# Storing an expert's output as two packed tiles instead of one tile of whole rows

## The chip, the cores and the metric

The kernel runs on one core of a Trainium2 chip. Its engines are TensorE (PE in the profile), VectorE (DVE), ScalarE (ACT), GpSimd (POOL) and SyncE (SP, which here only waits and issues DMA transfers); sixteen DMA engines move data between the chip's memory and the on-chip buffers. The metric is the device time of one execution in microseconds (us), as the median of several.

## The reference

One inference step of a model of two layers on 128 context tokens and 256 latent tokens, 384 in all, of width 1024, in float32. A layer is a block of four parallel token mixers (mLSTM, differential attention, gated linear attention, convolution) and then a mixture of experts. The change is in the experts:

```python
gl = h @ w_group_router                       # 4 groups, the best one is taken
el = h @ w_expert_router                      # 4 experts per group, the best two of it are taken
for gi in range(N_GROUPS):
    a = einsum('bsd,edf->bsef', h, w_e1[gi])  # 1024 -> 512
    b = einsum('bsd,edf->bsef', h, w_e3[gi])
    y = y + einsum('bsef,efd->bsd', silu(a) * b * w_all[:, :, gi, :, None], w_e2[gi])   # 512 -> 1024
x = x + g2 * y
```

## The kernel before

The sixteen experts (`NE`) of a layer are taken one after the other. Each expert e has room for `CAP` = 96 of the tokens that chose it, `BIG` = 64 and `SUB` = 32 of them handled apart. Their rows of 1024 numbers lie one expert after the other in a table in memory, `xs_d` (called `expert_in_rows` in the profile), into which GpSimd scatters them by indirect transfers. A second table, `ys_d` (`expert_out_rows`), takes the results.

For expert e, TensorE does in this order: `hidden(e)`, the product with the two first weight blocks (lines 1134 and 1139); `turn_rows(e + 1)`, which transposes the next expert's 96 rows (1124); `project(e - 1, 0)` and `project(e - 1, 1)`, the product with the third weight block of the expert before (1155); `turn_hidden(e)`, a transpose of the hidden values (1165, 1166). ScalarE computes the silu (1588) and copies what has been transposed (1562, 1592), VectorE multiplies silu by the other half (`open_hidden`, 2183) and empties the projection from PSUM (`keep_out`, 2136).

The projection is packed in PSUM so that all 128 partitions are used. Bank 5 holds tokens 0 to 63: partitions 0 to 63 the columns 0 to 511 of their results, partitions 64 to 127 the columns 512 to 1023. Bank 6 holds tokens 64 to 95: four groups of 32 partitions with 256 columns each. `keep_out` unpacks this with 2 + 4 copies into `x_y[e % 2]`, a tile of 96 partitions and 1024 columns, and marks `xy_ready` after each bank.

The order of transfers is written out by hand in SyncE's loop. For each e it waits until `hidden(e)` is done and issues the two first weight blocks of expert e + 2 (`fill`, line 505, 2048 KB each); then the rows of expert e + 3 (`load_rows`, line 600, 384 KB); then it waits for `project(e - 1)` and issues the third weight block of expert e + 1; then `store_rows(e - 1)` (line 604, 384 KB). At e = 14 the store comes ahead of that weight block. Weights lie in six buffers of 2 MB, which is two experts. Transfers of SyncE all go through one queue (q1 in the profile), which is worked off in order.

`keep_out(e)` waits until the store of expert e - 2, which read the same `x_y` buffer, has landed (`y_stored`). Expert 15 isn't stored; its rows stay on chip in `x_last` and are brought back to their tokens by a product. After the stores of experts 0 to 14 have all landed, GpSimd issues six indirect gathers from `ys_d` (line 2291), VectorE mixes the gathered rows, and TensorE transposes them. There are 15 stores in a layer and 30 in all.

Of the kernel before, what the change touches and what calls it, by code (L numbers as in the profile page):

```python
# [11 lines left out]
P = 128  # L12
D = 1024
# [5 lines left out]
KD = D // P  # L19
W = 512  # L20
# [6 lines left out]
NE = NG * EPG  # L27
EPS = 1e-6
LEVELS = 7
SUB = 32  # L30
# [114 lines left out]
def tok(t):  # L145
    return slice(t * P, (t + 1) * P)


CAP, BIG = 96, 64
# [28 lines left out]
def hybrid_step(nc, par_d, early_d, cst_d, x_d, wmod_d, wch_d, wtok_d, wgate_d, wbr_d, wout_d, we13_d, we2_d,  # L178
# [3 lines left out]
    with ExitStack() as ctx:  # L182
        def sb(name, shape):
            return ctx.enter_context(nc.sbuf_tensor(name, shape, F32))

        def sig(name, per_layer, credit=0):
            return Signal(ctx.enter_context(nc.semaphore(name)), per_layer, credit)
# [3 lines left out]
        def bank(b):  # L191
            return psum[b // 2][:, (b % 2) * 512:(b % 2) * 512 + 512]
# [5 lines left out]
        pc_flat = sb("pc", [P, NCH * 4 * T])  # L198
# [11 lines left out]
        scr = sb("scr", [P, 2 * 4 * T])  # L210
# [4 lines left out]
        ytok = sb("ytok", [P, NT, W])  # L215
# [18 lines left out]
        def pp(name, a=None, b=None):  # L234
            lo, hi = PAR[name]
            return par[:, lo + (a or 0):(lo + b if b is not None else hi)]

        def cc(name, a=None, b=None):
            lo, hi = CST[name]
            return cst[:, lo + (a or 0):(lo + b if b is not None else hi)]  # L240
# [68 lines left out]


        x_h = scr[:, 0:KD * CAP].rearrange("p (k n) -> p k n", k=KD)
        x_y = [scr[0:CAP, KD * CAP + i * D:KD * CAP + (i + 1) * D] for i in range(2)]
        x_last = x_y[(NE - 1) % 2]
        x_s = pc_flat[:, 13312:13312 + 3 * P].rearrange("p (a f) -> p a f", a=3)
        x_g = ytok[:, 2, 0:3 * P].rearrange("p (a f) -> p a f", a=3)
        x_gT = mva_flat[:, 0:4 * CAP].rearrange("p (c n) -> p c n", c=4)
        x_rows = [mva_flat[0:CAP, 512:1536], pc_flat[0:CAP, 12288:13312]]
        x_ab = psum[1][:, 0:6 * P].rearrange("p (a s f) -> p a s f", a=3, s=2)
# [125 lines left out]
        xgt_ready = sig("hidden_turned_ready", NE)  # L444
        xy_done = sig("expert_out_done", 2 * NE)
        xy_ready = sig("expert_out_ready", 2 * NE)
        y_stored = [sig(f"expert_out{i}_stored", (NE // 2 - i) * 16) for i in range(2)]
        back_in = [sig(f"back_rows{t}_in", 32) for t in range(NT)]
        mix_ready = sig("token_sum_ready", NT)
        mix_turned = sig("token_sum_turned", NT)  # L450
# [33 lines left out]
        def _(sp):  # L484
# [52 lines left out]
            for l in range(DEPTH):  # L537
# [63 lines left out]

                def store_rows(e):
                    sp.wait_ge(xy_ready.sem, xy_ready.at(l, 2 * e + 2))
                    sp.dma_start(ys_d[e * CAP:(e + 1) * CAP, :], x_y[e % 2]).then_inc(y_stored[e % 2].sem, 16)

                sp.wait_ge(scattered.sem, scattered.at(l, scattered.per_layer))
                load_rows(1)
# [1 line left out]
                for e in range(NE):  # L609
                    if e < NE - 2:  # L610
                        sp.wait_ge(xab_done.sem, xab_done.at(l, e + 1))
                        fill(l, ("exp", e + 2, 0))
                        fill(l, ("exp", e + 2, 1))
                    if e < NE - 3:
                        sp.wait_ge(xt_done.sem, xt_done.at(l, e + 2))
                        load_rows(e + 3)
                    if l + 1 < DEPTH and e == 3:
                        load_early(l + 1)
                        load_params(l + 1)
                    if e == NE - 2:  # L620
                        store_rows(e - 1)
                    if 1 <= e < NE - 1:
                        sp.wait_ge(xy_done.sem, xy_done.at(l, 2 * e))
                        fill(l, ("exp", e + 1, 2))
                    if e >= 1 and e != NE - 2:
                        store_rows(e - 1)
# [975 lines left out]
        def _(ve):  # L1602
# [64 lines left out]
            for l in range(DEPTH):  # L1667
# [37 lines left out]
                for d in range(2):  # L1705
# [3 lines left out]
                    o = ve.tensor_copy(small[rs, 61:62], rows[rs, R_NG, last:last + 1])  # L1709
# [12 lines left out]
                for t in range(NT):  # L1722
                    o = ve.scalar_tensor_tensor(la[:, t, :], bank(t), 0.0, scrB[:, t * 512:(t + 1) * 512],
                                                ALU.min, ALU.subtract)
# [29 lines left out]
                for i in range(8):  # L1754
                    d, h = divmod(i, H)
# [26 lines left out]
                    for t in range(NT):  # L1782
                        y = ytok[:, t, h * P:(h + 1) * P]
                        if d == 0:
                            o = ve.tensor_scalar(y, m_nd[:, t, 0:DV], small[:, 45 + t:46 + t], None, ALU.mult)
                        else:
                            o = ve.scalar_tensor_tensor(y, m_nd[:, t, 0:DV], small[:, 45 + t:46 + t], y,
                                                        ALU.mult, ALU.add)
# [66 lines left out]
                for h in range(H):  # L1855
                    o = ve.scalar_tensor_tensor(pc[:, MO, h, :], bank(h)[:, 0:T], pp("hn_m")[:, h:h + 1],
                                                pc[:, MO, h, :], ALU.mult, ALU.mult)
                o.then_inc(fin_done.sem, 1)

                for u in range(4):  # L1860
                    pair, d = divmod(u, 2)
                    q, k = pc[:, GQK, pair, :], pc[:, GQK, 2 + pair, :]
# [59 lines left out]
                for h in range(H):  # L1922
                    o = ve.scalar_tensor_tensor(pc[:, GR, h, :], bank(h)[:, 0:T], pp("hn_g")[:, h:h + 1],
                                                pc[:, GR, h, :], ALU.mult, ALU.mult)
# [71 lines left out]
                for h in range(H):  # L1996
                    o = ve.tensor_scalar(pc[:, DQ, h, :], bank(h)[:, 0:T], small[:, 36 + h:37 + h], None, ALU.mult)
# [4 lines left out]
                for n in range(8):  # L2002
                    ve.wait_ge(out_done.sem, out_done.at(l, n + 1))
                    for c, s in enumerate((CTX, LAT)):
                        o = ve.scalar_tensor_tensor(xT[:, n, s], bank(5 + n % 2)[:, s], mod[:, 16 + n, c:c + 1],
                                                    xT[:, n, s], ALU.mult, ALU.add)
# [75 lines left out]
                for t in range(NT):  # L2082
                    o = ve.tensor_scalar(first_pick[:, tok(t)], cc("iota"), rk[:, t, 0:1], None, ALU.is_equal)
# [33 lines left out]
                for t in range(NT):  # L2117
                    o = ve.tensor_scalar(last_pick[:, tok(t)], cc("iota"), rk[:, t, NE - 1:NE], rw[:, t, NE - 1:NE],
                                         ALU.is_equal, ALU.mult)
# [9 lines left out]
                def keep_out(e):  # L2129
                    for n in range(2):  # L2130
                        ve.wait_ge(xy_done.sem, xy_done.at(l, 2 * e + n + 1))
                        if n == 0 and e >= 2:
                            ve.wait_ge(y_stored[e % 2].sem, y_stored[e % 2].at(l, e // 2 * 16))
                        size, lo, width = ((BIG, 0, 512), (SUB, BIG, 256))[n]
                        for c in range(P // size):
                            o = ve.tensor_copy(x_y[e % 2][lo:lo + size, c * width:(c + 1) * width],  # L2136
                                               bank(5 + n)[size * c:size * c + size, 0:width])
                        o.then_inc(xy_ready.sem, 1)

                ve.wait_ge(spill_known.sem, spill_known.at(l, 1))  # L2140
                ve.wait_ge(pick_ready.sem, pick_ready.at(l, 2))
# [1 line left out]
                with ve.If(spilled > 0):  # L2143
# [9 lines left out]
                    with ve.Fori(0, NE) as i:  # L2153
                        for f in range(4):
                            e, s = e_t[:, f % 2, :], e_t[:, 2 + f % 2, :]
# [11 lines left out]
                        for n in range(KD):  # L2167
                            ve.wait_ge(y_done.sem, l * 128 + i * 8 + (n + 1))
                            for c, s in enumerate((CTX, LAT)):
                                o = ve.scalar_tensor_tensor(xT[:, n, s], bank(4 + n % 2)[:, s],  # L2170
                                                            mod[:, 40 + n, c:c + 1], xT[:, n, s],
                                                            ALU.mult, ALU.add)
# [12 lines left out]
                for e in range(NE - 1):  # L2185
                    open_hidden(e)
                    if e >= 1:
                        keep_out(e - 1)
                keep_out(NE - 2)
                open_hidden(NE - 1)  # L2190

# [20 lines left out]
                for n in range(KD):  # L2212
                    ve.wait_ge(out_done.sem, out_done.at(l, KD + n + 1))
                    for c, s in enumerate((CTX, LAT)):
                        o = ve.scalar_tensor_tensor(xT[:, n, s], bank(n % 2)[:, s], mod[:, 40 + n, c:c + 1],
                                                    xT[:, n, s], ALU.mult, ALU.add)
# [5 lines left out]
            for k in range(KD):  # L2222
                o = ve.scalar_tensor_tensor(hT[:, k, :], xT[:, k, :], cc("final")[:, k:k + 1], rstd[:, :], ALU.mult, ALU.mult)
# [215 lines left out]
```

## Time and profile before

| | |
|---|---|
| time, median of 3 runs | 2168.95 us (2163.21 to 2171.27) |
| the profiled execution, its own time | 2171.27 us |
| its span, from the first to the last instruction | 2169.5 us |
| busy share of TensorE, VectorE, ScalarE | 94%, 34%, 22% |
| granted TensorE clock, mean | 0.973 |
| memory read and written | 386.03 MB, 28.58 MB |

The profile is of one execution. The rows further down come from its page and from questions to its trace: the timeline, tables by line of the kernel and by stretch of time, the transfers, and the chain of work that ended last. Times in it count from the start of the span. An engine's idle time before an instruction stands in brackets, with what ended it. SPq is SyncE's issuing of a transfer; "to landing" is from that issue to the completion of the transfer. The expert stage of the first layer goes from about 797 us to 1100, that of the second from about 1838 to 2140.

### The profile page before, as it was taken

Reading aid. Unit: us, or ns where it says so; the run is one execution under the profiler, and the core shown is the slowest. Engines: PE = TensorE matmul, PEld = TensorE weight load, DVE = VectorE, ACT = ScalarE, POOL = GpSimd, SP = SyncE. Lnnn points to the kernel's source line nnn. Section 1 sums busy time; section 2 is a strip of 40 time slices with the busy share of each in tenths; the row PEclk is TensorE's granted clock in tenths of the full one; section 3 lists DMA queues with packets and bytes.
Section 4 is the critical chain, followed back from the end, with each engine's and each line's share of the span. In section 5 each row is a group of like instructions: output and inputs, shape, how many; then the busy total and the mean of one; then the engine's idle time right before and its main releaser. Section 6 shows DMA issues by size and latency. Waiting matters only on the chain.

```text
span 2169.5 us, 29796 instructions
## 1 busy us (share of the span) xinstructions
PE 2032.1 (94%) x12706; PEld 1104.0 (51%) x12706; DVE 745.4 (34%) x1981; ACT 470.3 (22%) x926; POOL 69.3 (3%) x97
## 2 busy tenths in 40 slices
PE   6999999999999969989889999999999997999986
PEld 3454556556555544434345565665655554444433
DVE  1382665323311121221243767532331113122114
ACT  2211233344100120000023123334420002110001
POOL 0000100000000110000010010000000001000001
PEclk9999999999999979999989999999999997999998
DMA  9666461221312549999832223111313243899992
GB/s 382 254 263 258 182 235 45 84 102 59 116 64 92 204 155 394 382 379 372 330 140 78 78 84 120 44 55 75 117 59 116 97 194 151 324 388 383 374 356 95
DMA packets 43575, 416.59 MB, mean 192 GB/s; under 512 B 5424, under 2 KB 5552, under 8 KB 17328
## 3 DMA queue, kind: packets, MB, share of 16 engines
q1 hardware_dynamic: 36960, 393.12, 47.5%
q0 software_dynamic: 6480, 21.51, 2.8%
q8 instruction: 104, 1.70, 0.3%
q14 instruction: 31, 0.25, 0.0%
HBM read 386.03 MB, written 28.58 MB: 191 GB/s over the span
## 4 chain that ended last, share of the span: by engine, by line
PE 80%; DMA 11%; another core or an unknown queue 4%; DVE 2%; ACT 1%; issue 1%; SPq 0%; DVEq 0%; ACTq 0%
PE psum L750 16%; PE psum L1033 15%; DMA ring<-we_in 9%; PE psum L1134 8%; PE psum L1048 8%; PE psum L753 6%; PE psum L1076 4%; PE psum L1139 4%; PE psum L1155 4%; PE psum L671 2%; PE psum L864 2%; DMA ring<-wmod_in 1%; DMA ring<-wch_in 1%; PE psum L728 1%
## 5 line engine op out<-in xcount | busy, mean ns | idle before, releaser
L750 PE MATMUL psum<-hT,ring 128*128 128x384 f32 x1088 | 368.0, 491 | 2.0 <-ACT pc L1327 1.9
L1033 PE MATMUL psum<-hT,ring 128*128 128x384 f32 x1024 | 343.2, 488 | 0.0
L750 PEld LDWEIGHTS psum<-hT,ring 128*128 128x128 f32 x1088 | 202.5, 191 | 143.4 <-issue 17.8
L1033 PEld LDWEIGHTS psum<-hT,ring 128*128 128x128 f32 x1024 | 192.3, 190 | 131.2
L1048 PE MATMUL psum<-pc,ring 128*128 128x384 f32 x512 | 175.6, 486 | 0.0
L1746 DVE SCALAR_TENSOR_TENSOR pc<-pc,par 128x128 f32<-128x128 f32 x480 | 159.5, 413 | 0.0
L2183 DVE TENSOR_TENSOR ytok<-pc,psum 128x384 f32<-128x384 f32 x32 | 17.8, 555 | 379.3 <-ACT pc L1588 379.3
L1134 PE MATMUL psum<-ring,scr 128*64 128x512 f32 x512 | 119.0, 619 | 27.0 <-issue 15.5
L2136 DVE COPY scr<-psum 64x512 f32<-64x512 f32 (+1 forms) x180 | 91.8, 510 | 127.7 <-PE psum L1155 126.0
L1048 PEld LDWEIGHTS psum<-pc,ring 128*128 128x128 f32 x512 | 95.4, 190 | 62.9 <-issue 1.5
L753 PE MATMUL psum<-ring,hT 128*128 128x512 f32 x288 | 126.1, 594 | 0.0
L1134 PE MATMUL psum<-pc,scr 128*64 128x512 f32 x512 | 115.0, 602 | 9.4 <-DMA pc<-we_in 9.4
L1963 DVE TENSOR_TENSOR mva<-mva,psum 128x384 f32<-128x384 f32 x48 | 26.6, 554 | 271.1 <-PE psum L1048 243.7
L1327 ACT ACTIVATE pc<-psum 128x384 f32<-128x384 f32 x72 | 35.3, 490 | 328.9 <-PE psum L750 328.8
L1155 PE MATMUL psum<-ring,mva 128*32 128x256 f32 (+1 forms) x768 | 92.5, 466 | 9.9 <-DMA ring<-we_in 9.9
L1588 ACT ACTIVATE pc<-psum 128x384 f32<-128x384 f32 x32 | 15.7, 491 | 392.5 <-PE psum L1139 339.1
L1525 ACT ACTIVATE mva<-psum 128x384 f32<-128x384 f32 x64 | 31.4, 491 | 320.0 <-PE psum L1033 320.0
L1134 PEld LDWEIGHTS psum<-ring,scr 128*64 128x64 f32 x512 | 40.2, 143 | 95.1 <-issue 95.1
L753 PEld LDWEIGHTS psum<-ring,hT 128*128 128x128 f32 x288 | 54.1, 190 | 65.3 <-issue 64.3
L1076 PE MATMUL psum<-pc,ring 128*128 128x384 f32 x256 | 83.1, 487 | 2.6 <-DVE pc L1965 2.6
L1155 PE MATMUL psum<-pc,mva 128*32 128x256 f32 (+1 forms) x672 | 77.3, 454 | 0.0
L1134 PEld LDWEIGHTS psum<-pc,scr 128*64 128x64 f32 x512 | 38.2, 138 | 75.8 <-issue 75.4
(341 smaller groups left out, 2101.7 us busy)
## 6 DMA issues: line engine op xcount, KB each, us to landing
ring<-we_in SPq DMA_DIRECT2D x48, 2048.0 KB, 19.4
pc<-we_in SPq DMA_DIRECT2D x48, 2048.0 KB, 19.9
ring<-wmod_in SPq DMA_DIRECT2D x42, 1024.0 KB, 5.7
ring<-wch_in SPq DMA_DIRECT2D x18, 2048.0 KB, 9.0
ring<-wgate_in SPq DMA_DIRECT2D x16, 2048.0 KB, 7.8
ring<-wbr_in SPq DMA_DIRECT2D x16, 1024.0 KB, 7.6
ring<-wtok_in SPq DMA_DIRECT2D x6, 2048.0 KB, 7.8
expert_out_rows<-scr SPq DMA_DIRECT2D x30, 384.0 KB, 22.8
```

The source lines that it names most:

```text
L671: mm = pe.matmul(bank((6, 5, 5)[g])[32 * j:32 * j + 32, :], cond_pad[:, k, shift:shift + 32], wv[:, k, :], start=m == first and half == 0, ...
L750: mm = pe.matmul(F[:, 0:T], wv[:, k, n * P:(n + 1) * P], hT[:, k, :], start=k == 0, stop=k == KD - 1)
L753: mm = pe.matmul(F, hT[:, k, tok(n)], wv[:, k, :], start=k == 0, stop=k == KD - 1)
L864: pe.matmul(psum[hh][SUB * b:SUB * b + SUB, o:o + SUB], ks, qs, start=True, stop=True, skip_group_check=True)
L1033: mm = pe.matmul(bank(5 + n % 2)[:, 0:T], wv[:, k, (n % 4) * P:(n % 4 + 1) * P], hT[:, k, :], start=k == 0, stop=k == KD - 1)
L1048: mm = pe.matmul(bank(7)[:, 0:T], wv[:, c, (n % 4) * P:(n % 4 + 1) * P], pc[:, MERGE_SLOT[i], c, :], start=c == 0, stop=c == 3)
L1076: mm = pe.matmul(bank(5 + n % 2)[:, 0:T], wv[:, k, (n % 4) * P:(n % 4 + 1) * P], merged[:, k, :], start=k == 0, stop=k == KD - 1)
L1134: pe.matmul(bank(2)[BIG * h:BIG * h + BIG, :], x_h[:, k, 0:BIG], w[h][:, k, :], start=k == 0, stop=k == KD - 1, skip_group_check=True)
L1139: mm = pe.matmul(bank(3)[SUB * c:SUB * c + SUB, 0:256], x_h[:, k, BIG:CAP], w[c // 2][:, k, part], start=k == 0, stop=k == KD - 1, skip_gr ...
L1155: mm = pe.matmul(bank(5 + n)[size * c:size * c + size, 0:width], x_gT[:, f, lo:lo + size], w2[:, f, c * width:(c + 1) * width], start=f == ...
L1746: o = ve.scalar_tensor_tensor(dst, src, taps[:, c, j:j + 1], dst, ALU.mult, ALU.add)
L2136: o = ve.tensor_copy(x_y[e % 2][lo:lo + size, c * width:(c + 1) * width], bank(5 + n)[size * c:size * c + size, 0:width])
```

## The change

VectorE now copies each bank as it stands in PSUM, packed, into a tile `x_y[e % 2]` of 128 partitions and 768 columns: 512 from bank 5 and 256 from bank 6. The unpacking is left to the store, which becomes two transfers. The first writes the rows of tokens 0 to 63, in memory as two halves of 64 rows of 512 numbers, the second those of tokens 64 to 95, as four quarters of 32 rows of 256 numbers. Each adds 16 to `y_stored`, so the waits on it count 32 per store. The tiles for silu (`x_s`) and for the hidden product (`x_g`) move into the columns of `scr` that this leaves free, and the last expert's rows (`x_last`) to other columns of it.

```diff
-        x_y = [scr[0:CAP, KD * CAP + i * D:KD * CAP + (i + 1) * D] for i in range(2)]
-        x_last = x_y[(NE - 1) % 2]
-        x_s = pc_flat[:, 13312:13312 + 3 * P].rearrange("p (a f) -> p a f", a=3)
-        x_g = ytok[:, 2, 0:3 * P].rearrange("p (a f) -> p a f", a=3)
+        x_y = [scr[:, 768 * (i + 1):768 * (i + 2)] for i in range(2)]
+        x_last = scr[0:CAP, 768:768 + D]
+        x_s, x_g = (scr[:, c:c + 3 * P].rearrange("p (a f) -> p a f", a=3) for c in (2304, 2688))
...
-        y_stored = [sig(f"expert_out{i}_stored", (NE // 2 - i) * 16) for i in range(2)]
+        y_stored = [sig(f"expert_out{i}_stored", (NE // 2 - i) * 32) for i in range(2)]
...
                 def store_rows(e):
                     sp.wait_ge(xy_ready.sem, xy_ready.at(l, 2 * e + 2))
-                    sp.dma_start(ys_d[e * CAP:(e + 1) * CAP, :], x_y[e % 2]).then_inc(y_stored[e % 2].sem, 16)
+                    sp.dma_start(ys_d[e * CAP:e * CAP + BIG, :].rearrange("t (h n) -> h t n", h=2), x_y[e % 2][:, 0:W])\
+                      .then_inc(y_stored[e % 2].sem, 16)
+                    sp.dma_start(ys_d[e * CAP + BIG:(e + 1) * CAP, :].rearrange("t (q n) -> q t n", q=4), x_y[e % 2][:, W:768])\
+                      .then_inc(y_stored[e % 2].sem, 16)
...
                         if n == 0 and e >= 2:
-                            ve.wait_ge(y_stored[e % 2].sem, y_stored[e % 2].at(l, e // 2 * 16))
-                        size, lo, width = ((BIG, 0, 512), (SUB, BIG, 256))[n]
-                        for c in range(P // size):
-                            o = ve.tensor_copy(x_y[e % 2][lo:lo + size, c * width:(c + 1) * width],
-                                               bank(5 + n)[size * c:size * c + size, 0:width])
-                        o.then_inc(xy_ready.sem, 1)
+                            ve.wait_ge(y_stored[e % 2].sem, y_stored[e % 2].at(l, e // 2 * 32))
+                        width = (W, 256)[n]
+                        ve.tensor_copy(x_y[e % 2][:, n * W:n * W + width], bank(5 + n)[:, 0:width]).then_inc(xy_ready.sem, 1)
```

## Rows read from the trace of the kernel before

**Rows 1.** The page: busy engines, and the DMA engines' share in 40 slices.

```profile
PE 2032.1 (94%) x12706; PEld 1104.0 (51%) x12706; DVE 745.4 (34%) x1981; ACT 470.3 (22%) x926; POOL 69.3 (3%) x97
...
DMA  9666461221312549999832223111313243899992
```

**Rows 2.** The page: the chain that ended last, by engine.

```profile
PE 80%; DMA 11%; another core or an unknown queue 4%; DVE 2%; ACT 1%; issue 1%; SPq 0%; DVEq 0%; ACTq 0%
```

**Rows 3.** Windows of the expert stages: length, busy time by engine, clock, DMA share, GB/s.

```profile
874.60:892.00 17.40, 17.40 (x157) 7.24 (x158) 3.62 (x7) 1.81 (x4) 0.00 (x0) 1.00 1.01 427
1871.00:1888.00 17.00, 17.00 (x155) 7.04 (x153) 3.29 (x7) 1.79 (x3) 0.00 (x0) 1.00 1.01 391
2062.00:2079.00 17.00, 14.85 (x123) 5.86 (x123) 3.06 (x6) 0.49 (x1) 0.00 (x0) 0.90 1.00 379
```

**Rows 4.** Timeline of layer 1, TensorE: start, length, what.

```profile
1897.74 0.88 PE L1124 MATMUL psum<-cst,mva 96*128 96x96 f32 x8
...
1915.08 0.88 PE L1124 MATMUL psum<-cst,pc 96*128 96x96 f32 x8
...
2020.15 0.88 PE L1124 MATMUL psum<-cst,pc 96*128 96x96 f32 x8
...
2028.89 7.09 PE L1134 MATMUL psum<-pc,scr 128*64 128x512 f32 x32 [1.93 <-DMA pc<-we_in]
...
2039.50 0.88 PE L1124 MATMUL psum<-cst,mva 96*128 96x96 f32 x8
2040.31 5.52 PE L1155 MATMUL psum<-ring,mva 128*64 128x512 f32 x48
```

**Rows 5.** Timeline of layer 1, what SyncE issues.

```profile
1897.87 1.29 SPq L505 DMA_DIRECT2D pc<-we_in  x2
...
2039.62 0.81 SPq L505 DMA_DIRECT2D pc<-we_in  x2
2040.48 0.43 SPq L600 DMA_DIRECT2D mva<-expert_in_rows  x1
2045.88 0.34 SPq L505 DMA_DIRECT2D ring<-we_in  x1
2047.64 0.33 SPq L604 DMA_DIRECT2D expert_out_rows<-scr  x1
```

**Rows 6.** The page: SyncE's queue over the span, and one transfer of small pieces.

```profile
q1 hardware_dynamic: 36960, 393.12, 47.5%
...
co_out<-pc POOLq DMA_DIRECT2D x16, 64.5 KB, 2.0
```

**Rows 7.** VectorE by line and shape: busy us, mean ns, idle before.

```profile
L2136 DVE COPY scr<-psum 32x256 f32<-32x256 f32 x120 | 50.6, 421 | 16.0 <-PE psum L1155 14.8
L2136 DVE COPY scr<-psum 64x512 f32<-64x512 f32 x60 | 41.3, 688 | 111.6 <-PE psum L1155 111.2
```

**Rows 8.** Transfers from 2119.5 to 2126: 40 slices, packets, MB, share.

```profile
DMA  0000000008999696931000000000000000000089
...
DMA packets 129, 0.46 MB, mean 71 GB/s; under 512 B 16, under 2 KB 16, under 8 KB 129
...
q1 hardware_dynamic: 112, 0.39, 20.1%
```

**Rows 9.** Timeline at the end of layer 1's experts, all engines.

```profile
2110.34 8.06 PE L1155 MATMUL psum<-ring,mva 128*64 128x512 f32 x48 [5.74 <-DMA ring<-we_in]
...
2124.02 1.05 POOL L2291 DMA_INDIRECT vals<-expert_out_rows,slot_back  x1 [290.65 <-DMA expert_out_rows<-scr]
...
2125.35 4.29 PE L1139 MATMUL psum<-pc,scr 128*32 128x256 f32 x64
...
2130.61 1.00 POOL L2291 DMA_INDIRECT ring<-expert_out_rows,slot_back  x1 [0.31 <-issue]
...
2132.80 0.49 ACT L1588 ACTIVATE pc<-psum 128x384 f32<-128x384 f32 x1 [27.67 <-remote]
```

**Rows 10.** The thirty stores of `expert_out_rows`: issue to landing.

```profile
DMA to landing us min/median/max: 3.0/21.5/28.6
```

## The prediction

> **What bounds the kernel now.** I began with the page. TensorE is busy for 94% of the span, VectorE for 34%, and in two places the DMA row stands at 9 for five or six slices in a row: these are the expert stages of the two layers [rows 1]. The chain that ended last is 80% PE and 11% DMA [rows 2], and the DMA part is weights. So the expert stage had to be looked at by itself. The windows show that all sixteen DMA engines are busy from its first experts to its last (share 1.00 to 1.01), at 391 GB/s early in layer 1, 379 late, and 427 in the fastest window of layer 0 [rows 3]. TensorE's timeline gives the pace. Early in layer 1 one expert takes 1915.08 - 1897.74 = 17.34 us with no wait; a hundred us later it takes 2039.50 - 2020.15 = 19.35 us, 1.93 us of it a wait for weights [rows 4]. TensorE starts with two experts of weights in hand, uses that lead up, and from then on the transfers set the pace. SyncE issues per expert two weight blocks of 2048 KB, rows of 384 KB, a third weight block, and the store of 384 KB [rows 5]: 6,684,672 bytes without the store, 7,077,888 with it, or 442,368 for each of the sixteen engines. In 19.35 us that is 22.9 bytes per ns and engine. Over the whole kernel the queue moved 393.12 MB in 47.5% of sixteen engines' span, 23.8 per ns and engine [rows 6]. What the DMA engines have to do in an expert stage is therefore worth its full time, and what VectorE has to do is worth nothing unless somebody waits for it.
>
> **The copies.** Removed are two copies of 64x512 (688 ns) and four of 32x256 (421 ns) per expert [rows 7], 3.06 us in all; added are one of 128x512 and one of 128x256. The trace has neither form. A copy's time goes by its columns and not its partitions as far as these rows tell (half the columns, a quarter of the elements, 0.61 of the time), so I take 0.69 and 0.42 us, 1.11 in all; the upper bound is that nothing is saved. VectorE is idle most of the stage, and these copies lie under the matmuls of the next expert's hidden product. The 30 x 1.95 us are worth nothing there. They count at one place, the last store of each layer, because gathers wait for it: 4 copies of the second bank become one, 1.26 us earlier. The other tiles that move (silu and gate output, the last expert's rows) keep their waits and sizes; the work that covers them is their own unchanged place in line. SyncE issues one more transfer per expert, 0.33 us [rows 5], while it would otherwise wait for TensorE; behind it in its queue are the next weights, which wait for the next hidden product anyway. Cover gone, that is 0.33 us an expert, 10 us in all.
>
> **The store.** Its bytes stay at 393,216, its shape does not. Before, both sides are led by 96 rows. The packets of a store that runs alone are 112, 96 rows and 16 small ones, and in the slices in which it runs the mean busy share of all sixteen engines reads up to 9 tenths [rows 8]: it is dealt to all sixteen. After the change the memory side of the first store is led by two halves (h, then 64 rows), that of the second by four quarters, though the on-chip side has 128 partitions. No transfer of size in this trace is led by so few. There are two ways to deal it: by rows, to sixteen engines as now, or by the leading dimension, to two and four engines. I take the second. Then engines 0 and 1, say, carry 262,144 / 2 = 131,072 bytes of the first store and, if the same engines serve the second, 131,072 / 4 = 32,768 more: 163,840 where they had 24,576, an excess of 139,264 bytes per store. Since a weight block is there only when all sixteen shares are, the two fullest engines then set the pace. The Trainium skill, page DMA: Bandwidth & Descriptors, section "Why a DMA increments its semaphore by 16 and not by 1", states that the number of engines is the largest one up to 16 that divides the slowest dimension of both sides, and that SyncE's transfers use the lowest-numbered ones; by it the stores go to two and four engines and the sum is the one below, while by the sixteen-way dealing seen in [rows 8] the sum would be the first rival's.
>
> What rate those two engines reach is unknown. With all sixteen busy it is 22.9 [rows 4, 5]; the fastest window gives 427 / 16 = 26.7 [rows 3]; the store alone, all sixteen writing, 0.39 MB in 20.1% of 6.5 us, so 18.8 [rows 8]. The other fourteen would now be idle a quarter of the time, so I take a little more than the average of 23.8: 24.3. An expert then costs (417,792 + 163,840) / 24.3 = 23.9 us on these engines, against 19.35 and 17.34 now; the bounds are 21.8 us (26.7) and, with weights at 22.9 and stores at 18.8, 27.0 us. TensorE's own 17.34 us fits under it, also when it slows: in the window 2062 to 2079 its granted clock was 0.90 after a wait [rows 3], and 48 matmuls that otherwise take 5.52 us [rows 4] took 8.06 after a wait of 5.74 [rows 9]; 2.5 us of that kind per expert end at 19.9, below 23.9.
>
> **The sum, per layer.** Fourteen stores are queued ahead of the last weight block, 14 x 139,264 / 24.3 = 80.2 us. The engines had no idle time to take this from, and the lead was used up before as well, so it all moves the end. Off goes what the old share gains from the better rate: some 243 us (1853 to 2096, in windows of 370 to 391 GB/s, 380 on average, [rows 3] have one near each end) at 380 / 16 = 23.75 in place of 24.3 is 5.5 us. The fifteenth store runs alone: before, it landed 3.0 us after its issue [rows 10]; 1.3 us of it data (20.1% of 6.5 us, [rows 8]); now 163,840 / 24.3 = 6.7 us plus the other 1.7, 8.4, so 5.4 more. It is on the path: after it lands GpSimd issues six gathers (2124.02 to 2131.61) and ScalarE's last silu starts 1.2 us after the sixth, at 2132.80, though the matmuls it needs had ended at 2129.64 [rows 9]. Against that stand the faster copies, 1.26, less one issue, 0.33. Together 80.2 - 5.5 + 5.4 - 0.9 = 79.2 us a layer, 158 for two. The profiled execution took 2171.3 us, 1.8 more than its span and 2.3 more than the median of 2168.95. From the median: 2327; I round to **2325 us**, 7% slower. With 26.7 the excess is 14 x 5.2 = 73 less 243 x (1 - 23.75/26.7) = 27, so 46, and 4 at the end: 100 in two layers, 2269. With 22.9 and 18.8 it is 14 x (8.7 - 1.1) = 107, and 6.5 at the end: 227 in two layers, 2396. VectorE's wait for the store of two experts earlier becomes tighter: landing was 21.5 us in the median and 28.6 at most [rows 10], and two periods are 48 us. With a queue of over one period ahead of it a store lands after some 35 us, so this wait should still be over in time. If it is not, the copy is late, behind it on VectorE stands the next gate product, and TensorE waits for both.
>
> **Rivals.**
> 1. *Dealt to sixteen engines all the same.* For it: every large transfer of this trace is [rows 8]. Against: none has so short a leading dimension. Then the bytes and the pace stay, each layer's end comes 1.26 - 0.33 = 0.9 us earlier, and the time is 2167 us. Smaller pieces could cost something: 160 more packets are ten per engine. A transfer of 128 rows of 516 bytes, eight per engine, lands in 2.0 us in all [rows 6], so ten packets cost well under 1 us; at 0.3 us on the fifteen or so that the stage waits for, an estimate, that is 5 us. This is the case on the other side: not slower, unless ten packets cost over 0.4 us each time.
> 2. *The skew is worse than its bytes.* SyncE can only run ahead as far as an engine's queue takes descriptors. If the two full ones block it, the other engines stand idle and the 1.7 us of each transfer that are not data show too. An expert would cost about 23.9 + 4; 15 x 4 x 2 = 120 more, 2445 us. For it: a pair of weight issues took 0.81 us mostly but 1.29 once at least [rows 5]. Against: that is rare, with a queue over a period long already.
> 3. *A gain from the copies.* VectorE's freed 59 us count somewhere. Against: in the rows of TensorE there is no wait for a copy. It would need over 11 us; the two ends of layers give 2.5.
>
> **Chances.** The skewed store 0.82, rival 2 0.05, rival 1 0.11, a gain 0.02. The predicted time is that of the first. Its own bounds are 2269 and 2396; a little beyond them, 2250 to 2405, holds about 0.95 of it, which is 0.79 in all, with a bit of rival 2. Less than 0.5% (11 us) can't be told from no change here. Slower by more 0.87, within 0.11, faster 0.02.
>
> **What the profile after would show.** The queue's packets: 36960 [rows 6] less 30 x 112 plus 30 x (256 + 6) is 41460 if two and four engines carry the stores, 42240 with sixteen. An expert in TensorE's timeline near 24 us from about the sixth on, most of the wait in front of the hidden product; mean DMA share in the stage down from 1.0 to about 0.75 though TensorE waits for DMA; the last store alone landing in 8 to 9 us in place of 3.0; VectorE's copies near 33 us in total where they were 92 [rows 7]. The forecast is wrong if the share stays at 1.0 and the last store lands in about 3 us, and too small if landing times pass 48 us and VectorE begins to wait for stores.

## The result: 5.8% slower, and the profile after

The changed kernel takes 2293.18 us in the median of 4 runs (2289.74 to 2295.50), the kernel before 2166.08 us in the median of 4: 127 us more, a ratio of 1.0584 with a 95% interval of 1.0554 to 1.0615. The forecast was 2325 us, in a range of 2250 to 2405; as a loss that is 156 us, where 127 were measured.

The page of the changed kernel: busy engines, DMA share in 40 slices, SyncE's queue, and the chain by engine.

```profile
PE 2069.4 (91%) x12706; PEld 1120.0 (49%) x12706; DVE 687.4 (30%) x1861; ACT 469.9 (21%) x926; POOL 69.7 (3%) x97
...
DMA  9766542212224387878532212122212438878862
...
q1 hardware_dynamic: 41460, 393.12, 44.9%
...
PE 67%; SPq 21%; DMA 7%; DVE 2%; issue 1%; ACT 1%; POOL 0%; POOLq 0%; DVEq 0%; ACTq 0%
```

Where the DMA row stood at 9 through the expert stages [rows 1] it now stands at 7 and 8, though the kernel is slower: some DMA engines are idle while TensorE waits for weights. The packets are 41460, the number that the prediction gave for stores on two and on four engines; sixteen engines would have made 42240. The chain has a new member, SyncE's own issuing, with 21% [rows 2 had 0%].

Windows of layer 1 of the changed kernel, the first before the weights set the pace, the others after; columns as in [rows 3].

```profile
1918.00:1936.00 18.00, 18.00 (x161) 7.24 (x157) 1.67 (x3) 1.79 (x3) 0.00 (x0) 1.00 1.00 387
1976.00:2000.00 24.00, 18.90 (x155) 7.76 (x155) 1.67 (x3) 1.79 (x3) 0.00 (x0) 0.93 0.76 291
2023.00:2047.00 24.00, 19.11 (x155) 8.16 (x155) 1.67 (x3) 1.79 (x3) 0.00 (x0) 0.93 0.78 297
2070.00:2095.00 25.00, 19.11 (x155) 8.17 (x155) 1.67 (x3) 1.79 (x3) 0.00 (x0) 0.87 0.78 288
```

The share falls from 1.00 to between 0.76 and 0.78 and the throughput from 387 to between 288 and 297 GB/s, in the stretch where weights bound the kernel. The timeline of TensorE there, which answers to [rows 4] with lines two higher:

```profile
2059.64 0.88 PE L1126 MATMUL psum<-cst,pc 96*128 96x96 f32 x8
...
2070.57 8.78 PE L1136 MATMUL psum<-pc,scr 128*64 128x512 f32 x32 [4.13 <-DMA pc<-we_in]
...
2082.87 0.88 PE L1126 MATMUL psum<-cst,mva 96*128 96x96 f32 x8
```

One expert takes 23.23 us here. The nine of layer 1 between 1988.09 and 2202.74 (both are starts of transposes) take 23.85 on average, against the 23.9 of the prediction and 19.35 before. The wait in front of the hidden product has gone from 1.93 to 4.13 us, and after such waits the granted clock is lower (0.87 to 0.93 in the windows): the 32 matmuls take 8.78 us where they took 7.09. That is hidden, since the weights are later still.

SyncE's issues in the same stretch, which answer to [rows 5]:

```profile
2054.74 14.70 SPq L605 DMA_DIRECT2D expert_out_rows<-scr  x1
2069.48 7.88 SPq L504 DMA_DIRECT2D ring<-we_in  x2
2077.41 0.59 SPq L599 DMA_DIRECT2D pc<-expert_in_rows  x1
2078.04 0.60 SPq L504 DMA_DIRECT2D pc<-we_in  x1
2078.69 0.56 SPq L603 DMA_DIRECT2D expert_out_rows<-scr  x1
2079.28 17.14 SPq L605 DMA_DIRECT2D expert_out_rows<-scr  x1
```

An issue that took 0.33 us before takes 14.70 and 17.14 when it is the second store, and the weights behind it 7.88 for two. So SyncE stands in the issue of a transfer for most of an expert. Whether that is a cause of the loss or a sign of full engines is taken up below. VectorE's copies by shape, against [rows 7]:

```profile
L2137 DVE COPY scr<-psum 128x512 f32<-128x512 f32 x30 | 20.8, 692 | 124.0 <-PE psum L1157 89.1 <-DMA expert_out_rows<-scr 34.9
L2137 DVE COPY scr<-psum 128x256 f32<-128x256 f32 x30 | 12.7, 425 | 33.3 <-PE psum L1157 33.3
```

They are 33.5 us in place of 91.9, and nobody gains by it. Three of them waited for a store (34.9 us of VectorE's idle time), a wait that the prediction expected to be over in time. The end of layer 1, against [rows 9]:

```profile
2217.13 7.62 PE L1157 MATMUL psum<-ring,mva 128*64 128x512 f32 x48 [7.59 <-DMA ring<-we_in]
2220.46 2.42 SPq L504 DMA_DIRECT2D pc<-we_in  x1
2223.70 0.69 DVE L2137 COPY scr<-psum 128x512 f32<-128x512 f32 x1 [14.14 <-DMA expert_out_rows<-scr]
...
2225.82 3.76 SPq L605 DMA_DIRECT2D expert_out_rows<-scr  x1
2231.70 3.66 PE L1141 MATMUL psum<-pc,scr 128*32 128x256 f32 x64
...
2235.43 0.49 ACT L1590 ACTIVATE scr<-psum 128x384 f32<-128x384 f32 x1 [25.36 <-PE psum L1141]
...
2242.28 1.05 POOL L2290 DMA_INDIRECT vals<-expert_out_rows,slot_back  x1 [354.08 <-DMA expert_out_rows<-scr]
```

The third weight block of expert 15 is issued only at 2220.46, and the last store lands behind it: the chain of waits has it as one piece.

```profile
2225.82 15.62 DMA expert_out_rows<-scr
```

The sum by layer goes by two more instants: the first transposed rows of the stage, and the first product with the last expert's rows. First the kernel before, then the changed one:

```profile
1850.62 0.88 PE L1124 MATMUL psum<-cst,pc 96*128 96x96 f32 x8
...
2146.95 1.46 PE L1253 MATMUL psum<-gaT,scr 96*128 96x384 f32 x4
```

```profile
1902.01 0.88 PE L1126 MATMUL psum<-cst,pc 96*128 96x96 f32 x8
...
2261.85 1.46 PE L1255 MATMUL psum<-gaT,scr 96*128 96x384 f32 x4
```

From the first transposed rows (1902.01 here, 1850.62 before) to the last wait for weights (2217.13, 2110.34) layer 1 takes 315.1 us in place of 259.7, 55.4 more; from there to the first product with the last expert's rows 44.7 in place of 36.6, 8.1 more. Layer 0 has 314.3 for 264.5, 49.8 more, and 44.9 for 37.2, 7.7 more. That is 121.0 us; the spans of the two profiled executions differ by 116.3, the rest of this execution having been some 5 us shorter. The medians differ by 127; of that the two layers account for 121, and the other 6 are not traced to a place.

### The profile page after: what moved, and what is told of

Read it like the earlier page. It is cut to its first block, busy times and chain, and to the rows that moved or that the text cites. A ratio compares the mean times of both kernels' runs of the same rounds, so it can differ in the third digit from the quotient of the medians.

```text
span 2285.8 us, 29706 instructions
## 1 busy us (share of the span) xinstructions
PE 2069.4 (91%) x12706; PEld 1120.0 (49%) x12706; DVE 687.4 (30%) x1861; ACT 469.9 (21%) x926; POOL 69.7 (3%) x97
## 3 DMA queue, kind: packets, MB, share of 16 engines
q1 hardware_dynamic: 41460, 393.12, 44.9%
## 4 chain that ended last, share of the span: by engine, by line
PE 67%; SPq 21%; DMA 7%; DVE 2%; issue 1%; ACT 1%; POOL 0%; POOLq 0%; DVEq 0%; ACTq 0%
PE psum L752 15%; PE psum L1035 15%; SPq L605 14%; PE psum L1050 7%; PE psum L755 5%; SPq L504 5%; PE psum L1078 4%; PE psum L1136 2%; DMA ring<-we_in 2%; PE psum L1157 2%; PE psum L673 1%; PE psum L866 1%; DMA ring<-wmod_in 1%; DMA expert_out_rows<-scr 1%; DMA ring<-wch_in 1%
## 5 line engine op out<-in xcount | busy, mean ns | idle before, releaser
L1136 PE MATMUL psum<-ring,scr 128*64 128x512 f32 x512 | 137.3, 697 | 65.3 <-DMA ring<-we_in 55.4
L2182 DVE TENSOR_TENSOR scr<-scr,psum 128x384 f32<-128x384 f32 x32 | 17.7, 555 | 499.2 <-ACT scr L1590 499.2
L1136 PE MATMUL psum<-pc,scr 128*64 128x512 f32 x512 | 127.7, 656 | 32.5 <-DMA pc<-we_in 32.5
L1136 PEld LDWEIGHTS psum<-ring,scr 128*64 128x64 f32 x512 | 46.3, 160 | 145.7 <-issue 144.3
L1590 ACT ACTIVATE scr<-psum 128x384 f32<-128x384 f32 x32 | 15.7, 490 | 488.9 <-PE psum L1141 488.9
L1329 ACT ACTIVATE pc<-psum 128x384 f32<-128x384 f32 x72 | 35.2, 489 | 327.5 <-PE psum L752 327.4
L1136 PEld LDWEIGHTS psum<-pc,scr 128*64 128x64 f32 x512 | 43.2, 150 | 106.7 <-issue 106.4
L2137 DVE COPY scr<-psum 128x512 f32<-128x512 f32 (+1 forms) x60 | 33.4, 558 | 157.2 <-PE psum L1157 122.3
```

The costliest lines, as they stand in the source:

```text
L1136: pe.matmul(bank(2)[BIG * h:BIG * h + BIG, :], x_h[:, k, 0:BIG], w[h][:, k, :], start=k == 0, stop=k == KD - 1, skip_group_check=True)
L1329: o = ac.activation(pc[:, b, n, :], B[:, 0:T], ACT.Copy, scale=G_SCALE if b == GQK and n < 2 else 1.0)
L2137: ve.tensor_copy(x_y[e % 2][:, n * W:n * W + width], bank(5 + n)[:, 0:width]).then_inc(xy_ready.sem, 1)
```

## The experiments

Each ratio is to the kernel before as it ran beside the experiment: a median of 2165.34 us for the six transfers, the two single stores and the cut at 62 rows; 2162.50 for the cut at 64 rows, the stores from expert 12 on, the stores from GpSimd and the late gathers; 2165.33 for the last two. "Skewed" stands for a store whose bytes lie on few of the sixteen engines.

### Six evenly dealt transfers

```diff
-  sp.dma_start(ys_d[e * CAP:e * CAP + BIG, :].rearrange("t (h n) -> h t n", h=2), x_y[e % 2][:, 0:W])
-  sp.dma_start(ys_d[e * CAP + BIG:(e + 1) * CAP, :].rearrange("t (q n) -> q t n", q=4), x_y[e % 2][:, W:768])
+  for h in range(2):
+      sp.dma_start(ys_d[e * CAP:e * CAP + BIG, h * W:(h + 1) * W], x_y[e % 2][BIG * h:BIG * h + BIG, 0:W])
+  for q in range(4):
+      sp.dma_start(ys_d[e * CAP + BIG:(e + 1) * CAP, q * 256:(q + 1) * 256], x_y[e % 2][SUB * q:SUB * q + SUB, W:768])
```

> The changed kernel with its packed tile kept, but each store written as six transfers, two of 64 partitions and four of 32, so that both sides of each are led by 64 or 32 rows. Bytes, piece sizes (2 KB and 1 KB), copies and places of the tiles are those of the change. Theory (the store's bytes lie on two and four engines, and the fullest engines set the pace): the whole loss goes, 2163 to 2170 us, 36960 - 30 x 112 + 30 x (256 + 96) = 44160 packets in the queue, the windows of the stage back at a DMA share of 1.0 and an expert at 17.3 to 19.4 us. Rival (small pieces, or the moved tiles, cost the time): still 2280 to 2300 us. Rival (more transfers per store cost the time): above 2293 us, as it now has six.

Measured: 2167.77 us in the median of 12 runs, a ratio to the kernel before of 1.0013 (0.9996 to 1.0030). The page's row for the queue, and two windows of layer 1:

```profile
q1 hardware_dynamic: 44160, 393.13, 47.7%
...
1976.00:2000.00 24.00, 22.73 (x211) 9.71 (x211) 1.67 (x3) 1.79 (x3) 0.00 (x0) 1.00 1.01 392
2070.00:2095.00 25.00, 23.73 (x204) 9.89 (x204) 1.67 (x3) 1.79 (x3) 0.00 (x0) 1.00 1.02 394
```

All of the loss is gone with the packed tile, the pieces of 2 KB and 1 KB and the moved tiles still there, and with three times as many transfers. What is left is how the transfers are led: by 64 or 32 here, by two or four in the change.

### One store of the two

The changed kernel, with only the second store written as four transfers of 32 rows:

> The changed kernel with only its second store (tokens 64 to 95) written as four transfers of 32 rows; the first stays led by two halves. Theory: the fullest two engines carry 131,072 + 8,192 = 139,264 bytes of a store, 114,688 more than before, against 139,264 more in the change. If the second store's four engines take in the first store's two, the loss shrinks in proportion, 127 x 0.82 = 105, so 2265 to 2278 us. If they were four other engines, the fullest would hold 131,072 in the change and the time would not fall: 2290 to 2300 us.

Measured: 2261.70 us, ratio 1.0442 (1.0408 to 1.0476), 96 us over the kernel before, where the change has 127. So the four engines of the second store take in the two of the first: giving each of them 24,576 bytes less saves 31 us. It came out 3 us under the expected 2265 to 2278.

And with only the first store written as two transfers of 64 rows:

> The changed kernel with only its first store (tokens 0 to 63) written as two transfers of 64 rows; the second stays led by four quarters. Theory: the fullest four engines carry 16,384 + 32,768 = 49,152 bytes of a store, 24,576 more than before; in proportion 127 x 0.18 = 22 us, 2180 to 2192 us, and down to 2168 if engines run faster by as much when twelve of them have less to do. Rival (every transfer whose memory side has quarters is slow in itself): over 2200 us.

Measured: 2185.00 us, ratio 1.0090 (1.0058 to 1.0123), 20 us. The quarters alone cost little, since four engines share them.

### The same skew without the change

The kernel before, each store cut after row 62:

```diff
-  sp.dma_start(ys_d[e * CAP:(e + 1) * CAP, :], x_y[e % 2]).then_inc(y_stored[e % 2].sem, 16)
+  for lo, hi in ((0, 62), (62, CAP)):
+      sp.dma_start(ys_d[e * CAP + lo:e * CAP + hi, :], x_y[e % 2][lo:hi, :]).then_inc(y_stored[e % 2].sem, 16)
```

> The kernel before (unpacked tile, old copies, whole rows of 4 KB), with each store cut into two transfers of 62 and 34 rows. Nothing of the change is in it. Theory: neither 62 nor 34 can be dealt evenly to more than two engines, so the two fullest carry 393,216 / 2 = 196,608 bytes, 172,032 more than before, 1.24 times the excess of the change: 2166 + 127 x 1.24 = 2315 to 2330 us, with 36960 - 30 x 112 + 30 x (96 + 4) = 36600 packets. Rival (the packed layout, its small pieces or its access in halves and quarters cost the time): 2166 to 2172 us, as the rows are whole and the pieces large.

Measured: 2319.35 us, ratio 1.0714 (1.0679 to 1.0749), 154 us. The page's row for the queue, a window and two hidden products of layer 1:

```profile
q1 hardware_dynamic: 36600, 393.12, 44.3%
```

```profile
2045.00:2070.00 25.00, 19.94 (x157) 8.16 (x159) 3.62 (x7) 1.79 (x3) 0.00 (x0) 0.91 0.68 262
```

```profile
2045.29 9.22 PE L1136 MATMUL psum<-pc,scr 128*64 128x512 f32 x32 [4.47 <-DMA pc<-we_in]
2069.61 8.78 PE L1136 MATMUL psum<-ring,scr 128*64 128x512 f32 x32 [4.78 <-DMA ring<-we_in]
```

Whole rows of 4 KB, the old copies and the old tile, and yet the loss, for a count of rows. The four versions in order of the excess on the fullest engines per store: 24,576 bytes cost 20 us, 114,688 cost 96, 139,264 (the change) 127, 172,032 cost 154. That is 8.0 to 9.1 us of kernel time for each 10,000 bytes of excess in each of the thirty stores. The control to it, a cut after row 64:

> Control to the cut at 62 rows: the kernel before with each store cut into two transfers of 64 and 32 rows of 4 KB. Both counts divide by sixteen. Theory: dealt evenly, 2163 to 2170 us, 36960 + 30 x 16 = 37440 packets. Rival (two transfers per store cost the time): near the 2319 us of the cut at 62.

Measured: 2168.34 us, ratio 1.0017 (1.0001 to 1.0033), 37440 packets. One of its ten executions took 5224.40 us for no known cause; the ratio leaves it out. Two rows make the difference of 151 us.

### Which stores count

```diff
 def store_rows(e):
     sp.wait_ge(xy_ready.sem, xy_ready.at(l, 2 * e + 2))
+    if e < 12:
+        ...
+        return
     sp.dma_start(ys_d[e * CAP:e * CAP + BIG, :].rearrange("t (h n) -> h t n", h=2), x_y[e % 2][:, 0:W])
```

> The changed kernel with the stores of experts 0 to 11 written as six transfers led by 64 or 32 rows, and only those of experts 12, 13 and 14 led by halves and quarters. Two ways to count which stores the time pays for. The prediction's: fourteen stores are ahead of the last weights, so those of experts 12 and 13 cost (139,264 / 24.3 =) 5.7 us each and the fifteenth 4.5, 16 us a layer and 32 in all: about 2197 us. The count made after the result: TensorE's last wait for weights is for the third block of expert 14, which is issued ahead of the store of expert 12, so only stores 0 to 11 are in front of it and the last three cost what the end of the layer does, 12.5 us in two layers by the profile of the change: 2170 to 2180 us.

Measured: 2180.31 us, ratio 1.0081 (1.0056 to 1.0106), or 12 to 23 us more. That is at the upper edge of the 2170 to 2180 that go with twelve stores, and below the 32 us more (2197) that go with fourteen. Its timeline at the last wait for weights of layer 1 (the window ends within these matmuls):

```profile
2113.62 1.97 PE L1170 MATMUL psum<-ring,mva 128*64 128x512 f32 x4 [4.55 <-DMA ring<-we_in]
```

From the first transposed rows to this wait it takes 264.5 us in layer 0 and 259.2 in layer 1, where the kernel before takes 264.5 and 259.7: the skewed stores of experts 12 and 13 cost nothing up to there. The rest of the layers is 6.2 and 3.6 us longer. So twelve stores per layer are in front of this wait, not fourteen, and the last three cost only at the end.

### The stores issued by GpSimd

```diff
-  sp.dma_start(ys_d[e * CAP:e * CAP + BIG, :].rearrange("t (h n) -> h t n", h=2), x_y[e % 2][:, 0:W])
+  gp.dma_start(ys_d[e * CAP:e * CAP + BIG, :].rearrange("t (h n) -> h t n", h=2), x_y[e % 2][:, 0:W])
```

and the second likewise.

> The changed kernel with the same two transfers per store, issued by GpSimd in place of SyncE. SyncE no longer stands in its queue behind a full engine, and the third weight block of expert 15 no longer stands behind a store. Theory 1 (two fixed engines hold the bytes and set the pace, SyncE's standing costs nothing): if GpSimd's transfers go to the same engines, 2275 to 2300 us. Theory 2 (the loss is SyncE standing 15 us in the issue of the store while weights wait behind it): 2165 to 2180 us, with an engine pace of 19 us or less. Theory 1 with engines that change from transfer to transfer, so that the shares even out over some stores: 2165 to 2200 us. If it is fast, these two can't be told apart by the time alone; the landing times of the stores (long: full engines; short: free ones) and the DMA share (1.0 or below) have to.

Measured: 2191.66 us, ratio 1.0140 (1.0114 to 1.0166). The queues by packets, and two windows of layer 1:

```profile
q1 hardware_dynamic: 33600, 381.32, 46.0%
q0 software_dynamic: 26640, 33.46, 4.8%
```

```profile
1940.00:1957.00 17.00, 17.00 (x155) 6.99 (x151) 0.74 (x2) 1.79 (x3) 0.00 (x0) 1.00 1.01 374
1975.00:1992.00 17.00, 11.70 (x87) 4.71 (x81) 1.48 (x3) 1.79 (x3) 1.49 (x2) 0.80 1.02 356
```

The DMA share is back at 1.01 and 1.02, so no few engines hold up the rest in these windows, and most of the loss is gone. It does not show which of the two did it, the even load or that SyncE no longer stands, for both changed at once. The stores are other ones too: they have 672 packets each in place of 262, and they land late (35.3 us in the median for the second, up to 47.3), so that VectorE waits for them before its copy (19 times, 273.6 us) and TensorE for VectorE. That is the wait which the prediction had called tight, in another kernel. The 25 to 36 us that are still lost may come from it; no run shows that apart.

### Two side questions

ScalarE's last silu in the kernel before starts 1.2 us after GpSimd's sixth gather [rows 9]. The kernel before with `gp.wait_ge(xs_ready.sem, xs_ready.at(l, NE))` ahead of the gathers:

> The kernel before with one wait more: GpSimd issues the six gathers only after ScalarE's silu of expert 15. In the kernel before that silu starts 1.2 us after the sixth gather was issued, though its matmuls ended 3 to 4 us earlier; in the changed kernel, where the gathers come late, it starts at once. If GpSimd's issuing is what holds ScalarE, the silu now starts within 0.3 us of the end of the matmuls, the end of each layer comes some 2 us earlier and the time is 2160 to 2163 us. If it is not (a late record, a fetch), the silu stays late, the gathers are later too, and the time is 2167 to 2175 us.

Measured: 2174.09 us, ratio 1.0049 (1.0034 to 1.0064). Its timeline at the end of layer 1:

```profile
2128.95 0.49 ACT L1588 ACTIVATE pc<-psum 128x384 f32<-128x384 f32 x1 [22.78 <-PE psum L1139]
...
2130.30 1.05 POOL L2292 DMA_INDIRECT vals<-expert_out_rows,slot_back  x1 [298.23 <-ACT pc L1588]
...
2138.84 1.09 PE L1171 MATMUL psum<-cst,vals 128*128 128x128 f32 x8 [2.25 <-DVE vals L2196]
...
2143.13 1.97 PE L1171 MATMUL psum<-cst,vals 128*128 128x128 f32 x8 [3.19 <-DVE vals L2196]
```

The silu is on time, 0.07 us after its matmuls (2125.22 + 3.66), so half of the expectation held: this silu comes late only where it falls among the gathers. The gain of 2 us a layer did not come, and the time missed the 2160 to 2163 that were expected. TensorE now waits for the gathered rows, and after the second of these waits eight matmuls take 1.97 us where they take 1.04 in the kernel before. From the last wait for weights to the first product with the last expert's rows the two layers have 38.8 and 39.6 us in place of 37.2 and 36.6. That is 4.6 us; the rest of the 7 to 14 us that the ratio gives is not traced.

What stands ahead of the last weights costs its full time; the same should hold for the parameters of the next layer, which are loaded at expert 3. In the kernel before they were moved behind the third block of expert 14:

> The kernel before with the loads of the next layer's small weights and parameters (512 and 1744 KB) issued at the end of expert 13's round in place of expert 3's, so that they stand behind the third weight block of expert 14, the last one that TensorE waits for. By the same account as for the stores (only what stands ahead of that block counts) 144,384 bytes per engine leave the way in layer 0, at 23.2 per ns 6.2 us; the end of the layer gives some 2 back, as the last store then finds the queue busy. 2158 to 2164 us where the kernel before has 2165. If bytes in the stage did not set the pace, no change.

Measured: 2164.39 us, ratio 0.9997 (0.9978 to 1.0015). The total can't be told from no change, and is just above the 2158 to 2164 that were expected. In the timeline, layer 0 takes 258.8 us to its last wait for weights in place of 264.5, 5.7 less, and 2.3 more from there on, near the 6.2 and 2 of the account. The five traces with even stores up to that wait and the parameters in their old place have 263.7 to 264.8 there, so this difference is clear. Layer 1, where nothing was moved, is less sharp: 257.2 here, and 259.2 to 262.1 in the others.

> The packed tile with each store as six evenly dealt transfers, and the parameter loads late as in the run beside it. If the two are independent, the same as that run, 2158 to 2165 us, 0.1 to 0.3% under the kernel before.

Measured: 2161.95 us, ratio 0.9986 (0.9968 to 1.0004). Layer 0 takes 259.8 us to its last wait for weights, as in the run before it. No version here is shown to beat the kernel before.

## Why the prediction was right, and where it was off

**The bound and the dealing** were right. The transfers set the pace of the expert stage, and a store whose memory side is led by two halves goes to two engines. The packet count gave it (41460), the mean share gave it (0.76 to 0.78 for an expected 0.75), the even dealing took the loss away, and 62 rows brought it about without the change. The Trainium skill, page DMA: Bandwidth & Descriptors, section "Why a DMA increments its semaphore by 16 and not by 1", has the rule for the number of engines: the largest number up to 16 that divides the slowest dimension of both sides. By it 62 and 34 rows go to two engines and 64 and 32 to sixteen, and the runs agree, with 2319 and 2168 us. The same section of the Trainium skill says that SyncE's transfers go to the lowest-numbered engines, by which the two would be among the four. The 31 us between the change and the version with only its first store skewed agree with that. No row shows the load of a single engine; its bytes are worked out from the way of dealing.

**The rate** was near: 24.3 bytes per ns were assumed, a choice between 22.9 and 26.7, and that it was met so closely in layer 1 is luck. One of the two full engines moves, by the way of dealing, 7,659,520 bytes between the first transposed rows and the last wait of layer 1 (14 pairs of first blocks, 13 third blocks, 13 loads of rows, 12 stores); in 315.1 us that is 24.3. In layer 0 the next layer's parameters come on top (144,384 bytes per engine), and 7,803,904 bytes in 314.3 us are 24.8. The same sum for the kernel before gives 23.1 and 23.2.

**The sum was off in two terms,** and both made it too large, by 11.4 and 7.8 us a layer. "Fourteen stores are queued ahead of the last weight block" should have read twelve: TensorE's last wait is for the third block of expert 14, which SyncE issues ahead of the store of expert 12. The block of expert 15 has time until after its hidden product. Twelve stores are 12 x 139,264 / 24.3 = 68.8 us, not 80.2. And the gain of the old share from the better rate was put at 5.5 us, from windows in GB/s. By bytes it is 13.3: 5,988,352 bytes in 259.7 us were 23.1 per ns before, and 24.3 in their place saves 259.7 - 246.4 = 13.3. Together 55.5 us, against 55.4 in the trace of layer 1. This agreement is arithmetic and no test, since the rate was taken from the same 315.1 us and the same twelve stores; with the 24.8 of layer 0 the two terms give the 49.8 of that layer, 6 less. What tests the count of twelve is the expert-12 run, where two skewed stores behind the count cost nothing up to the last wait.

**The end of the layer** came out at 8 us where 4.5 were forecast, by another way, so that this term's nearness is luck. The last store did not land in 8.4 us but in 15.6, since the third block of expert 15 had been issued late, behind the skewed store 13, and stood in front of it. VectorE's copy of expert 14's first bank waited for store 12 (until 2223.70). Against that, ScalarE's silu was no longer late, as the gathers came after it. I had put that hold on the path and let it move along with the store.

**The copies** cost 0.69 and 0.42 us as assumed. Their 58 us are worth nothing that can be measured: the six even transfers keep the new copies, and their ratio is 0.9996 to 1.0030. That speaks against rival 3, and against rival 1's fear of 5 us for small pieces; that the stores would be dealt to sixteen engines, as rival 1 had it, the packets rule out.

**Rival 2** was right in what one would see and wrong in the price. SyncE does stand, 14 to 17 us in most of the second stores, and other engines are idle meanwhile; but an expert costs 23.85 us and not 28. The two full engines move their bytes at 24.3 per ns, more than the 23.1 of all sixteen before, so they can't have stood waiting for SyncE for long. In the version with 62 rows SyncE stands in all its transfers and the pace is 24.3 us for 614,400 bytes, 25.3 per ns. SyncE's 21% of the chain is thus read as a sign of a full engine. A version in which the same two engines are full and SyncE never stands wasn't tried, so this is an argument from rates, and a share of SyncE's own in the loss stays possible.

## What to carry to other kernels

Look at the outermost dimension of both sides of every transfer that SyncE issues in a stage bound by transfers: if one of them is 2 or 4, or a count like 62, a few engines carry it all. In the profile it shows as a DMA share below 1 while an engine waits for DMA, fewer packets than sixteen per transfer would give, and long issues. To price bytes in such a stage, find the last wait that they can stand in front of, and take the rate from bytes over time between two waits.

## What the runs showed of the hardware

- Which engines a SyncE transfer loads goes by its leading counts: the same 393,216 bytes cost 154 us more in thirty stores cut at 62 rows and 0 to 7 us cut at 64.
- A ScalarE instruction can come late while GpSimd issues a series of indirect transfers: the silu came 1.2 to 1.3 us after the last of six in both layers of the kernel before, with its matmuls done 3.2 and 4.2 us earlier, and 0.07 us after its matmuls when the gathers were made to come later. It is no general hold. In the changed kernel ScalarE's copy at 2243.19 starts 0.1 us after its matmuls (2237.73 + 5.34), within the first gather (2242.28 + 1.05). Why the silu is held and the copy is not stays open.
- SyncE's issue of a store took up to 22.4 us in the changed kernel, against 0.33 us at most in the kernel before.
- The same two transfers issued by GpSimd had 672 packets per store in place of 262, and the mean share of the sixteen engines was 1.01 and 1.02 in the windows shown.
